# A two-layer fp32 block with a state-space tail: split weight blocks in pairs, and rearrange a seven-product gate stage

## The diff under test

The first sum into `y` is a copy, so `y` is not cleared. In the first gated tile the bank that the first transposes still hold is used last, and q3 and q4 trade banks. The low part of the weight sums signals a semaphore of its own, waited for behind q4 and q3. The result sums work on two banks at once (some signs turn for that). Layer-0 blocks from gate1 on that are not part of the weight sums get their low part two at a time, by one instruction.

```diff
+def paired(pos, u):
+    return pos.layer == 0 and LG["gate1"].unit <= u < LG[f"down{NJ - 1}_0"].unit and quad_of(pos, u)[1] is None
...
-        hi = [sb(f"hi{s}", [P, KU, W], F32R) for s in range(SLOTS)]
-        lo = [sb(f"lo{s}", [P, KU, W], F32R) for s in range(SLOTS)]
+        hi_pair = [sb(f"hi_pair{n}", [P, 2 * KU, W], F32R) for n in range(SLOTS // 2)]
+        lo_pair = [sb(f"lo_pair{n}", [P, 2 * KU, W], F32R) for n in range(SLOTS // 2)]
...
-            return {"p1": first[:, 0, :], "q6": first[:, 1, :], "q5": second[:, 0, :], "q7": second[:, 1, :],
-                    "p2": early[:, 0, :], "q3": early[:, 1, :], "q4": late[:, 0, :], "q8": late[:, 1, :]}
+            return {"p1": first[:, 0, :], "q6": first[:, 1, :], "q7": second[:, 0, :], "q5": second[:, 1, :],
+                    "p2": early[:, 0, :], "q4": early[:, 1, :], "q3": late[:, 0, :], "q8": late[:, 1, :],
+                    "q75": second[:, :, :], "p2q4": early, "q3q8": late}
...
-                    if n == 0 and j == 1:
+                    three(o["q4"], xh[:, 2 * n + 1, far], xl[:, 2 * n + 1, far], t4, begin, False)
+                    if first_turn(pos, j) and n == 0:
                         pe.wait_ge(mixed_done, 1)
-                    three(o["q3"], *mixed[0], b22, begin, False)
+                    else:
+                        three(o["q3"], *mixed[0], b22, begin, False)
+                    pe.wait_ge(sums_low, pos.n("quad", 4 * (j - 1) + m + 1))
                     three(o["q6"], *mixed[2], t2, begin, end)
                     if enter is not None:
                         enter()
                     three(o["q5"], *mixed[1], t1, begin, end)
-                    three(o["q7"], *mixed[3], t3, begin, end)
-                    if n == 0:
-                        after_turn(pe, pos, LTP[f"h{j - 1}"])
-                    three(o["q4"], xh[:, 2 * n + 1, far], xl[:, 2 * n + 1, far], t4, begin, False).then_inc(unit_used, 1)
+                    last = three(o["q7"], *mixed[3], t3, begin, end)
+                    if first_turn(pos, j) and n == 0:
+                        eight(pos, j, 1, o, 0)
+                        after_turn(pe, pos, LTP["h0"])
+                        three(o["q3"], *mixed[0], b22, True, False).then_inc(unit_used, 2)
+                        eight(pos, j, 1, o, 1)
+                    else:
+                        last.then_inc(unit_used, 1)
+                        for k in range(2):
+                            eight(pos, j, n + 1, o, k)
...
@@ def split(pos, u), VectorE
+                    if quad > 1 or pos.turn is not None:
+                        dve.wait_ge(sums_low, pos.n("quad", quad - 1))
...
+                if paired(pos, u):
+                    if u % 2:
+                        n = s // 2
+                        dve.wait_ge(hi_done, pos.n("unit", u + 1))
+                        nc.vector.tensor_tensor(lo_pair[n][:, :, :], raw_pair[n][:, :, :], hi_pair[n][:, :, :].bitcast(F32),
+                                                ALU.subtract).then_inc(split_done, 2)
+                    return
...
-                last = nc.vector.tensor_tensor(lo[s][:, :, 0:w], raw[s][:, :, 0:w], hi[s][:, :, 0:w].bitcast(F32),
-                                               ALU.subtract)
+                nc.vector.tensor_tensor(lo[s][:, :, 0:w], raw[s][:, :, 0:w], hi[s][:, :, 0:w].bitcast(F32),
+                                        ALU.subtract).then_inc(split_done, 1)
                 if part == 1:
                     dve.wait_ge(sums_high, pos.n("quad", quad))
-                    last = nc.vector.tensor_tensor(sums_l[:, :, :], sums[:, :, :], sums_h[:, :, :].bitcast(F32),
-                                                   ALU.subtract)
-                last.then_inc(split_done, 1)
+                    nc.vector.tensor_tensor(sums_l[:, :, :], sums[:, :, :], sums_h[:, :, :].bitcast(F32),
+                                            ALU.subtract).then_inc(sums_low, 1)
...
-                        nc.vector.memset(y[:, :, :], 0.0)
...
+                        if j == 0 and pos.turn is None:
+                            nc.vector.tensor_copy(part, a[:, :, :]).then_inc(acc_read[g.parity], 1)
+                        else:
+                            nc.vector.tensor_tensor(part, part, a[:, :, :], ALU.add).then_inc(acc_read[g.parity], 1)
...
-                        nc.vector.tensor_tensor(part_v[:, 0, :], part_u[:, :], o["q5"], ALU.add)
-                        nc.vector.tensor_tensor(sg[:, 1, :], part_u[:, :], o["q7"], ALU.add)
+                        nc.vector.tensor_tensor(gu[:, 1:3, :], o["q75"], part_u[:, :].unsqueeze(1).to_broadcast([P, 2, W]),
+                                                ALU.subtract)
                         dve.drain()
-                        nc.vector.tensor_tensor(part_v[:, 1, :], part_v[:, 0, :], o["q7"], ALU.add)\
+                        nc.vector.tensor_tensor(gu[:, 3, :], gu[:, 2, :], o["q7"], ALU.add)\
                           .then_inc(acc_read[up.parity], 1)
                         units.before(pos, g, 14, LU + SLOTS)
                         after_units(dve, pos, j, 15)
-                        nc.vector.tensor_tensor(sg[:, 0, :], sg[:, 0, :], o["p2"], ALU.add)
-                        nc.vector.tensor_tensor(sg[:, 1, :], o["q4"], sg[:, 1, :], ALU.subtract)
+                        nc.vector.tensor_tensor(gu[:, 0:2, :], gu[:, 0:2, :], o["p2q4"], ALU.add)
                         dve.drain().then_inc(gate_sums, 1)
                         units.ahead(pos, up)
                         after_units(dve, pos, j, 16)
-                        nc.vector.tensor_tensor(part_v[:, 0, :], part_v[:, 0, :], o["q3"], ALU.add)
-                        nc.vector.tensor_tensor(part_v[:, 1, :], part_v[:, 1, :], o["q8"], ALU.add)
+                        nc.vector.tensor_tensor(gu[:, 2:4, :], o["q3q8"], gu[:, 2:4, :], ALU.subtract)
```

More of the change, by code:

```diff
@@ L331, in build @@
         raw = [raw_pair[s // 2][:, KU * (s % 2):KU * (s % 2 + 1), :] for s in range(SLOTS)]
-        hi = [sb(f"hi{s}", [P, KU, W], F32R) for s in range(SLOTS)]
-        lo = [sb(f"lo{s}", [P, KU, W], F32R) for s in range(SLOTS)]
+        hi_pair = [sb(f"hi_pair{n}", [P, 2 * KU, W], F32R) for n in range(SLOTS // 2)]
+        lo_pair = [sb(f"lo_pair{n}", [P, 2 * KU, W], F32R) for n in range(SLOTS // 2)]
+        hi, lo = [[pair[s // 2][:, KU * (s % 2):KU * (s % 2 + 1), :] for s in range(SLOTS)] for pair in (hi_pair, lo_pair)]
         h = sb("h", [P, NT, D])
@@ L389, in build @@
         qxT = at_offset("qxT", r_at + 8192, [P, HX, T])
-        sg = at_offset("sg", r_at, [P, NT, W])
-        hm = [at_offset(f"hm{n}", r_at + 4096 * (1 + n), [P, NT, W]) for n in range(2)]
+        gu = at_offset("gu", r_at, [P, 2 * NT, W])
+        sg = gu[:, 0:NT, :]
+        hm = [at_offset(f"hm{n}", r_at + 4096 * (2 - n), [P, NT, W]) for n in range(2)]
         rsb = sb("rsb", [P, T])
@@ L407, in build @@
         h2l = at_offset("h2l", row_at + (-row_at) % 512, [P, 4, T], F32R)
-        part_u = at_offset("part_u", r_at + 4096, [P, W])
-        part_v = at_offset("part_v", r_at + 8192, [P, NT, W])
+        part_u = at_offset("part_u", r_at + 8192, [P, W])
         sums_at = r_at + 12288
@@ L562, in build @@
         sums_high = sem("sums_high")
+        sums_low = sem("sums_low")
         mixed_made = sem("mixed_made")
@@ L1291, in down, with first_turn @@
                         product(pos, LG[f"down{j}_{n}"], *hidden_halves(layer, j))
+                def first_turn(pos, j):
+                    return j == 1 and pos.turn is None
                 def three(o, ah, al, b, start, stop):
@@ L1298, in seven @@
                 def seven(pos, j, n, o, enter=None):
-                    s, m = (LG[f"gate{j}"].unit + 2 * n) % SLOTS, n // 2
+                    u = LG[f"gate{j}"].unit + 2 * n
+                    s, m = u % SLOTS, n // 2
                     begin, end = n == 0, n == 6
@@ L1306, in seven @@
                     mixed = [(x_mixed_h[:, k, m, :], x_mixed_l[:, k, m, :]) for k in range(4)]
-                    pe.wait_ge(split_done, pos.n("unit", LG[f"gate{j}"].unit + 2 * n + 1 + SLOTS))
+                    pe.wait_ge(split_done, pos.n("unit", u + 1 + SLOTS))
                     three(o["p1"], xh[:, 2 * n, near], xl[:, 2 * n, near], b11, begin, end)
                     three(o["p2"], xh[:, 2 * n + 1, near], xl[:, 2 * n + 1, near], b21, begin, False).then_inc(unit_used, 1)
-                    pe.wait_ge(split_done, pos.n("unit", LG[f"gate{j}"].unit + 2 * n + 2 + SLOTS))
-                    if n == 0 and j == 1:
+                    pe.wait_ge(split_done, pos.n("unit", u + 2 + SLOTS))
+                    three(o["q4"], xh[:, 2 * n + 1, far], xl[:, 2 * n + 1, far], t4, begin, False)
+                    if first_turn(pos, j) and n == 0:
                         pe.wait_ge(mixed_done, 1)
-                    three(o["q3"], *mixed[0], b22, begin, False)
+                    else:
+                        three(o["q3"], *mixed[0], b22, begin, False)
```

(59 more changed lines are left out.)

## The program it belongs to

```python
def swiglu(h, w_gu, w_down):
    gu = jnp.einsum('bsd,dcf->bscf', h, w_gu)          # D = 2048, FFN_HIDDEN = 5632, 256 tokens
    return jnp.einsum('bsf,fd->bsd', jax.nn.silu(gu[:, :, 0]) * gu[:, :, 1], w_down)

def first_block(x, ...):
    for l in range(2):
        ...                                            # mixing and memory attention
        ff = swiglu(rms_norm(h, f_pre_g[l]), f_w_gu[l], f_w_down[l])
        h = h + rms_norm(ff, f_post_g[l])
    return h
```

## Baseline

| | |
|---|---|
| time, median of 3 runs | 3016.34 us (3015.71 to 3016.9) |
| profiled execution: its time / its span | 3014.48 / 3012.8 us |
| TensorE matmul busy | 2989.0 us (99%) |
| VectorE busy | 2218.0 us (74%) |
| ScalarE busy | 1603.9 us (53%) |
| `lo` (L2268), 1032 blocks, mean | 1213 ns |
| `hi` (L1525), 1032 blocks, mean | 1050 ns |
| the layer-0 tiles lie at | about 541 to 1195 us |

### Profiler output for the unedited kernel

One profiled execution on the slowest core, in us unless ns is written; L12 is line 12 of the kernel. 1 busy time (PEld: TensorE's weight loads), 2 busy tenths in 40 slices (PEclk: granted clock), 3 DMA queues, 4 the chain that ended last, 5 costly groups with the idle time before them and its releaser, 6 DMA issues.

```text
span 3012.8 us, 43987 instructions
## 1 busy us (share of the span) xinstructions
PE 2989.0 (99%) x15508; PEld 2520.5 (84%) x15508; DVE 2218.0 (74%) x2631; ACT 1603.9 (53%) x2104; POOL 61.5 (2%) x98
## 2 busy tenths in 40 slices
PE   9999999999999999999999999999999999999999
PEld 8888888788888888888888888888888788788887
DVE  6677857899888898777767656556665767888764
ACT  6655647455555555655556455555554555444543
POOL 0000000000000000000000000000000100000000
PEclk9999999999999999999999999999999999999999
DMA  9765555555566656554655666666666555676555
GB/s 334 243 190 162 187 172 176 180 196 196 195 196 205 198 191 212 191 178 152 196 170 187 212 210 207 199 206 217 207 209 203 164 188 188 223 239 214 168 192 173
DMA packets 167934, 596.90 MB, mean 198 GB/s; under 512 B 18845, under 2 KB 26201, under 8 KB 164953
## 3 DMA queue, kind: packets, MB, share of 16 engines
q1 hardware_dynamic: 150432, 545.33, 55.2%
q10 hardware_dynamic: 14888, 36.86, 3.5%
q0 software_dynamic: 2464, 12.67, 1.3%
HBM read 577.99 MB, written 17.07 MB: 198 GB/s over the span
## 4 chain that ended last, share of the span: by engine, by line
PE 82%; DVE 9%; ACT 3%; DMA 2%; DVEq 2%; issue 2%; ACTq 0%; SPq 0%; POOLq 0%; POOL 0%
PE acc L791 18%; PE acc L793 18%; PE acc L792 18%; PE acc L797 3%; DVE lo L2268 3%; PE tp L1294 2%; PE tp L1295 2%; PE tp L1296 2%; DMA raw_pair<-in_stream 2%; PE acc L806 2%; PE acc L809 2%; PE acc L808 2%; PE acc L799 2%; PE tp L895 1%; PE acc L1294 1%
## 5 line engine op out<-in xcount | busy, mean ns | idle before, releaser
L2268 DVE TENSOR_TENSOR lo<-raw_pair,hi 128x1024 fp32r<-128x1024 f32 x1032 | 1239.9, 1213 | 525.3 <-ACT hi L1525 512.3
L1525 ACT ACTIVATE hi<-raw_pair 128x1024 fp32r<-128x1024 f32 x1032 | 1075.6, 1050 | 999.9 <-PE acc L793 622.3
L791 PE MATMUL acc<-hi,xhl 128*128 128x512 f32 (+2 forms) x1832 | 708.7, 387 | 3.9 <-DVE lo L2268 1.3
L793 PE MATMUL acc<-hi,xhl 128*128 128x512 f32 (+2 forms) x1832 | 702.0, 383 | 0.0
L792 PE MATMUL acc<-lo,xhl 128*128 128x512 f32 (+2 forms) x1832 | 701.7, 383 | 0.0
L791 PEld LDWEIGHTS acc<-hi,xhl 128*128 128x128 f32 x1832 | 344.2, 188 | 74.3 <-DVE lo L2268 6.4
L793 PEld LDWEIGHTS acc<-hi,xhl 128*128 128x128 f32 x1832 | 344.1, 188 | 67.3
L792 PEld LDWEIGHTS acc<-lo,xhl 128*128 128x128 f32 x1832 | 344.5, 188 | 64.1
L797 PE MATMUL acc<-xhl,hi 128*128 128x512 f32 x640 | 229.3, 401 | 0.0
L791 PE MATMUL acc<-hi,hTh 128*128 128x512 f32 x504 | 196.7, 390 | 0.0
L793 PE MATMUL acc<-hi,hTl 128*128 128x512 f32 x504 | 196.2, 389 | 0.0
(11 more groups left out here) (524 smaller groups left out, 4414.2 us busy)
## 6 DMA issues: line engine op xcount, KB each, us to landing
raw_pair<-in_stream SPq DMA_DIRECT2D x1032, 512.0 KB, 4.2
turn_scratch<-made ACTq DMA_DIRECT2D x8, 1024.0 KB, 6.7
gpost<-in_post_g POOLq DMA_DIRECT2D x6, 1024.0 KB, 7.3
rotc<-turn_scratch ACTq DMA_DIRECT2D x8, 512.0 KB, 6.1
rots<-turn_scratch ACTq DMA_DIRECT2D x8, 512.0 KB, 8.2
u_stack<-u_scratch ACTq DMA_DIRECT2D x24, 128.0 KB, 4.1
h<-in_mem ACTq DMA_DIRECT2D x2, 1024.0 KB, 7.2
xT<-in_x_cols ACTq DMA_DIRECT2D x4, 512.0 KB, 6.7
```

The costliest lines, as they stand in the source:

```text
L791: nc.tensor.matmul(o, ah, high, start=first, stop=False)
L793: last = nc.tensor.matmul(o, al, high, start=False, stop=final)
L1525: nc.scalar.activation(hi[s][:, :, 0:w], raw[s][:, :, 0:w], ACT.Copy).then_inc(hi_done, 1)
L2268: last = nc.vector.tensor_tensor(lo[s][:, :, 0:w], raw[s][:, :, 0:w], hi[s][:, :, 0:w].bitcast(F32), ALU.subtract)
```

## A guess before measuring

TensorE, never short of work for long, was taken to bound layer 0's gated tiles, so only gaps in its stream count. From 3016 us, minus 10 gained, plus 19 lost to later pairs: 3025 us, range 3011 to 3031.

## Measured

Change in run time: +0.29%.

The changed kernel takes 3025.35 us (3023.91 to 3026.51), the kernel before 3016.22 us in the same comparison: a ratio of 1.0029, 95% interval 1.0019 to 1.0040. It is slower, with less work on VectorE and the same matmuls.

The account below looks back on a forecast made before the run.

Parts of the forecast that it names:

- The tile ends: Ends of ten layer-0 hidden tiles: later pairs make TensorE wait 0.7 us, then 1.1 us; 18 to 19 us lost.
- The gains: Layer-0 gated tiles: gaps in TensorE's stream that the change removes or shortens; about 10 us saved.
- the two small waits: Weight-loader idle for the weight sums' low part, 5.6 us, and before the last output sum's q5 products, 2.7 us; both removed.
- The first tile: First gated tile: the 4.3 us clearing pause goes, one of nearly the same size returns products later; 2 us gained.

## Looking back

### Why the prediction was right

**The main cause.** The kernel became slower because VectorE takes up the low part of an even block only together with the odd one. At the end of each of ten hidden tiles that puts the first block of the down products behind the result sums, and the third block behind the whole chain of sums, silu and gating, and TensorE waits for both. With every block split singly and all else of the change kept, the kernel took 3002.34 us instead of 3025.35; with pairs put alone into the kernel before, 3042.39 instead of 3016.38. So pairs cost 23 to 26 us and the rest of the change gives 14 to 17.

**The tile ends: right, and nearly in size.** The prediction said that the pair would start where the kernel before split the second block, some 2.7 us behind the first of the result sums, be done about 5 us behind that sum, and hold TensorE for 0.7 us, and that the next pair would come behind the gating and hold it for another 1.1: 18 to 19 us in ten tiles. The trace has the pair's end 4.98 us behind the start of the sum (649.18 to 654.16) and waits of the weight loader of 0.74 to 0.81 and 1.13 to 1.16 us in all ten tiles, 19.3 us together. The loader's idle time overstates the loss a little: held against the usual spacing of 0.227 us, the matmuls behind these twenty waits are 16.4 us late in all. With the blocks of the first two down tiles alone split singly the time fell by 16.7 us, to 3008.65.

**What the sum left out on the loss side.** A third wait of the loader, 0.38 to 0.41 us in nine tiles, stands at the first ordinary block of the next gate stage: the pair there comes behind the addition of the last down result. It adds 3.6 us of loader idle, by which the matmuls are 2.3 us late. Together the losses are 18.7 us.

**The gains: too high in their own terms.** The prediction took the idle time of the weight loader for time lost, 5.6 and 2.7 us for the two small waits. Both went, as forecast, but the matmuls behind them had been only 4.2 and 1.4 us late. The first tile was counted at 2 us, a pause of 4.3 us against one of nearly that size. The new pause measured 3.6 us, so the exchange gives 0.7 us and not 2. That makes 6.3 us where 10 were forecast. What the prediction did not look at is TensorE's clock behind the pause: in the profiled run of the kernel before it stood at half for 5.8 us, in that of the changed kernel it did not, which is worth about 2.5 us more (an estimate, last section). With it, 18.7 - 6.3 - 2.5 = 9.9 us, and the stage grew by 9.9 us in the profiled runs. The forecast overstated some terms and left others out, and these cancelled: that the median fell on it to within a microsecond is partly luck, that it was slower is not.

The 14 and 23 us that the runs give are another split of the same difference. Without pairs the first tile has neither its pause (0.5 us is left) nor the half clock, so the gains are 14.0 us; the pair's pause in that tile, which the prediction had set against the gains, is then among the 23.0 us that pairs cost.

**Why fewer instructions on VectorE did not help.** The change took 13.5 us of work from VectorE, 7.6 of it by merging (1239.9 us of block splits before, 1049.3 and 183.0 after). But TensorE did not wait for VectorE's load; it waited for single results at single places. Merging moves the first result to the end of the second. With the pairs kept together in order but run and counted as two instructions, the time was 3009.52 us: merging costs 15.8 us of the 23, and taking the even block up late the other 7.2.

**How the parts act on each other.** The rest of the change is worth more with pairs than without: 17.0 us (3042.39 to 3025.35) against 14.0. One place where the traces show it is the wait for the low part of the weight sums: with pairs alone it totals 20.0 us in 39 places (5.6 us in 10 in the kernel before), and with pairs and the rest of the change none is left. In the change that part has a semaphore of its own and two products stand ahead of the wait; neither was run alone. How the gain of 14.0 us is shared among the copy, the bank order, the semaphore and the wider sums was not taken apart by runs either.

### What to carry to other kernels

As this kernel counts results, an instruction that makes two gives the first one only when the second is done, and starts only when both inputs are there. Before two are merged, look up in the timeline who waits for the first and how far ahead of its use it is made at every place of the program, not in the steady state alone. The place to look at is where a prefetching engine has other in-order work between its splits, because a put-off item then waits behind all of that work: here VectorE did 13.5 us less work and the kernel took 9.1 us longer. A weight loader's idle time is not yet lost time: at the twenty tile-end places 19.3 us of it went with matmuls 16.4 us late, and with 16.7 us of time when those blocks were split singly.

### What the runs showed of the hardware

TensorE's clock after a pause. Stretches around the first gated tile's pause, of the kernel before (length, busy time of PE, PEld, DVE, ACT, POOL, granted clock, DMA share, GB/s):

```profile
544.00:548.30 4.30, 0.45 (x2) 0.03 (x1) 4.21 (x3) 0.00 (x0) 0.00 (x0) 0.89 0.51 168
548.30:554.10 5.80, 5.79 (x18) 4.58 (x18) 2.73 (x3) 2.91 (x3) 0.00 (x0) 0.50 0.00 0
```

The same of the changed kernel, the pause and what followed:

```profile
548.00:551.50 3.50, 0.36 (x2) 0.00 (x0) 3.42 (x3) 1.93 (x3) 0.00 (x0) 1.00 0.00 0
551.50:557.00 5.50, 5.44 (x24) 4.52 (x25) 4.20 (x6) 1.63 (x2) 0.00 (x0) 1.00 0.63 208
```

Before, TensorE stood for 3.86 us and then ran at 0.50, the 1.2 GHz level, for 5.8 us; after, it stood for 3.2 us and went on at 1.00, the 2.4 GHz level. The Trainium skill (TensorE: Matmul & The Clock Gate, section on the clock gate) has just these two levels and a throttled state behind idle time; the trace agrees. In the kernel with pairs alone, whose loader stood 3.8 us at this place, the clock granted over the 6 us that followed was 0.53.

The length of the pause alone does not tell which it will be. With the blocks of the first two down tiles split singly, TensorE stood at this place for the same 3.20 us as in the changed kernel, went on at full clock for 0.7 us, and then ran at half clock for 3.5 us:

```profile
547.00:550.50 3.50, 0.31 (x2) 0.00 (x0) 3.47 (x3) 1.89 (x2) 0.00 (x0) 1.00 0.00 0
551.20:554.70 3.50, 3.50 (x10) 2.70 (x9) 2.91 (x4) 0.00 (x0) 0.00 (x0) 0.51 0.81 300
```

Nor is it the same in every run of one kernel. The profiled run of the changed kernel, the fastest of its eight, has a mean granted clock of 1.000 over the whole run, but six of the eight have 0.999, as all runs of the kernel before have. In the three profiled runs with 0.999, read in slices of 100 us, the clock is below full only around this tile and at the end of the launch, where the runs with 1.000 have it too. So most runs of the changed kernel probably had a half clock here as well; no trace of them was kept.

What it costs: at half clock the eight transposes took 1.57 us instead of 1.02 and matmuls followed each other by 0.43 us instead of 0.227, which makes about 2.5 us for the 5.8 us stretch, an estimate from these rows. With the pairs run as two instructions, the six runs with a mean clock of 1.000 took 3008.56 to 3009.93 us and the four with 0.999 took 3010.45 to 3011.92, medians 1.7 us apart. In the changed kernel the two kinds overlap (3023.91 and 3025.35 us against 3024.22 to 3026.51).
